# Dot products and value-row sums shifted into the V stage, and a share of V's low parts given to GpSimd

**Trace summary.** How to read it: one execution, slowest core, us unless ns; L and a number is a source line. 1 busy time by engine, 2 the same in 40 slices (tenths; PEclk the granted TensorE clock), 3 DMA queues, 4 the chain that set the end, 5 groups by cost and what they waited for, 6 DMA issues and landing times.

```text
span 1074.1 us, 21125 instructions
## 1 busy us (share of the span) xinstructions
PE 1044.7 (97%) x6858; PEld 914.0 (85%) x6858; DVE 851.2 (79%) x1997; ACT 518.2 (48%) x1101; POOL 579.7 (54%) x543
## 2 busy tenths in 40 slices
PE   5999989989999999999999999999999999999997
PEld 3785685469999999999999999998888888888785
DVE  6916878627999999599999999736777777777767
ACT  3241135125555555654554444455555555555553
POOL 4992431136789999999999999780111111110000
PEclk9999999989999999999999999999999999999998
DMA  7340735254445555676666666558977777775552
GB/s 268 102 158 1 226 85 160 79 176 138 138 150 186 192 179 183 204 232 205 214 211 213 206 209 215 168 207 278 331 268 247 268 253 252 261 263 195 180 192 103
DMA packets 73791, 209.32 MB, mean 195 GB/s; under 512 B 11072, under 2 KB 20416, under 8 KB 73616
## 3 DMA queue, kind: packets, MB, share of 16 engines
q1 hardware_dynamic: 64096, 175.06, 47.6%
q0 software_dynamic: 9216, 33.56, 10.9%
q10 hardware_dynamic: 432, 0.14, 0.1%
HBM read 202.23 MB, written 4.73 MB: 193 GB/s over the span
## 4 chain that ended last, share of the span: by engine, by line
PE 96%; DVE 2%; DMA 1%; issue 0%; ACT 0%; SPq 0%; DVEq 0%
PE bank L848 39%; PE bank L941 31%; PE bank L924 5%; PE bank L618 5%; PE bank L628 3%; PE bank L829 3%; PE bank L636 1%; PE bank L696 1%; PE bank L869 1%; PE bank L968 1%; PE bank L802 1%; PE bank L594 1%; PE bank L794 1%; PE bank L677 1%; PE bank L715 1%; PE bank L662 1%
## 5 line engine op out<-in xcount | busy, mean ns | idle before, releaser
L1001 ACT ACTIVATE parts<-raw 128x512 fp32r<-128x512 f32 x532 | 335.5, 632 | 372.5 <-PE bank L848 234.6
L1867 POOL TENSOR_TENSOR parts<-raw,parts 128x512 fp32r<-128x512 f32 x292 | 387.7, 1346 | 99.7 <-ACT parts L1001 93.1
L848 PE MATMUL bank<-xw,parts 128*128 128x256 f32 (+1 forms) x3456 | 435.6, 286 | 0.8 <-issue 0.8
L848 PEld LDWEIGHTS bank<-xw,parts 128*128 128x128 f32 x3456 | 422.4, 190 | 2.1 <-issue 2.1
L941 PE MATMUL bank<-parts,w_hi 128*128 128x512 f32 x992 | 305.8, 389 | 0.0
L1744 DVE TENSOR_TENSOR parts<-raw,parts 128x512 fp32r<-128x512 f32 x248 | 168.2, 691 | 86.9 <-ACT parts L1001 83.8
L941 PEld LDWEIGHTS bank<-parts,w_hi 128*128 128x128 f32 x992 | 185.9, 188 | 39.7 <-DVE parts L1744 0.8
L941 PE MATMUL bank<-parts,w_lo 128*128 128x512 f32 x496 | 193.0, 389 | 0.0
L1902 POOL DMA_INDIRECT v_got<-in_blocks,row_u x32 | 37.3, 1166 | 204.5 <-DVE acc_s L1737 188.6
L941 PEld LDWEIGHTS bank<-parts,w_lo 128*128 128x128 f32 x496 | 93.1, 188 | 19.4
L1675 DVE TENSOR_SCALAR hot_g<-bank,idx_t 128x128 f32<-128x128 f32 x256 | 101.4, 396 | 0.0
(11 more groups left out here) (325 smaller groups left out, 1054.5 us busy)
## 6 DMA issues: line engine op xcount, KB each, us to landing
raw<-in_blocks SPq DMA_DIRECT2D x272, 512.0 KB, 3.4
w_ring<-in_w_in SPq DMA_DIRECT2D x5, 2048.0 KB, 8.6
w_ring<-in_w_out SPq DMA_DIRECT2D x2, 2048.0 KB, 8.4
s_samp<-in_state SPq DMA_DIRECT2D x8, 256.0 KB, 6.2
rows_ln<-in_rows SPq DMA_DIRECT2D x4, 512.0 KB, 6.5
out_hg_sample<-s_samp SPq DMA_DIRECT2D x8, 256.0 KB, 3.8
wglu<-in_w_glu SPq DMA_DIRECT2D x1, 1024.0 KB, 5.3
rows_emb<-in_rows SPq DMA_DIRECT2D x2, 512.0 KB, 5.6
```

The source lines that it names most:

```text
L848: last = mm(b[:, 0:cols], w[:, a, :], xw[:, x, c, 0:cols], start=(c == 0 and (a, x) == (0, 0)), stop=(c == DC - 1 and a == 1))
L1001: A(parts[:, q % 4, 0, :], raw[:, (s + 2) % 4, (q % 2) * 512:(q % 2 + 1) * 512], ACT.Copy).then_inc(hi_ready, 1)
L1867: G.tensor_tensor(parts[:, q % 4, 1, :], raw[:, (q // 2 + 2) % 4, (q % 2) * 512:(q % 2 + 1) * 512], parts[:, q % 4, 0, :].bitcast(F32), AL ...
```

**Old kernel.**

- time, median of 3 runs: 1074.26 us (1073.9 to 1075.44)
- the profiled execution's own time, its span: 1075.88 us, 1074.1 us
- TensorE busy, and its share of the chain that ended last: 1044.7 us (97%), 96%
- VectorE, GpSimd, ScalarE busy: 851.2 us (79%), 579.7 us (54%), 518.2 us (48%)
- U block products (L848) on the chain: 39%
- V block products (L941) on the chain: 31%
- one-hot products (L924) on the chain: 5%
- granted TensorE clock, mean: 0.994

**Reference program.**

```python
def block(xt):                       # PEER: xt are normalized tokens
    q = jnp.dot(xt, w_q).reshape(PEER_BLOCK, PEER_HEADS, 2, PEER_DHALF)
    s = jnp.einsum('thcd,hcnd->thcn', q, keys)
    s1, i1 = lax.top_k(s[:, :, 0], PEER_TOPK)
    s2, i2 = lax.top_k(s[:, :, 1], PEER_TOPK)
    ...
    e = (... * PEER_NKEYS + ...)     # numbers of the chosen experts
    g = jax.nn.softmax(sc, axis=-1)
    a = jax.nn.gelu(jnp.einsum('thkd,td->thk', u_tab[e].astype(F32), xt))
    return jnp.einsum('thk,thkd->td', g * a, v_tab[e].astype(F32))
```

**Change tried.** The dot products 0 to 15 stay in the group stage, now one every fourth group; dot products 16 to 31 and the U fetches 18 to 31 are done in V blocks 2 to 32, one every second block. The gelu of the dot products and its product with the gate move behind them. The V rows are fetched from V block 33 on, and added at every second block from block 36 to 98 (before, every third block from 8 to 101). In V blocks 2 to 123, GpSimd makes the low part of the second half, VectorE that of the first; both wait for the other's previous one, so that the count of `lo_ready` stays in order.

```diff
+DOTS_U = 16
+DOT_AT = 2
+ADD_AT = DOT_AT + 2 * (NG - DOTS_U) + 2
...
@@ ScalarE
-            act.wait_ge(dotted, NG)
-            A(a_s[:, :], a_s[:, :], ACT.Gelu_apprx_tanh).then_inc(act_s, 1)
...
-            with act.Fori(0, SUM_AT // 4 + 1, 1) as i:
+            with act.Fori(0, ADD_AT // 4 - 1, 1) as i:
+                v_round(i)
+            act.wait_ge(dotted, NG)
+            A(a_s[:, :], a_s[:, :], ACT.Gelu_apprx_tanh).then_inc(act_s, 1)
+            with act.Fori(ADD_AT // 4 - 1, SUM_AT // 4 + 1, 1) as i:
                 v_round(i)
@@ VectorE
-                if g % 2 == 0:
-                    dot(g // 2)
+                if g % 4 == 0:
+                    dot(g // 4)
...
-            dve.wait_ge(act_s, 1)
-            V.tensor_tensor(c_s[:, :], a_s[:, :], g_s[:, :], ALU.mult).then_inc(c_ready, 1)
...
-            dve.wait_ge(c_ready, 1)
...
             for n in range(2, NK):
-                for half in range(2):
+                dve.wait_ge(lo_ready, V_HALF + 2 * n)
+                for half in range(1 if n < TAIL else 2):
                     dve.wait_ge(hi_ready, V_HALF + 2 * n + half + 1)
                     V.tensor_tensor(v_parts(n, half, 1), raw[:, (n + 2) % 4, half * 512:half * 512 + 512],
                                     v_parts(n, half, 0).bitcast(F32), ALU.subtract).then_inc(lo_ready, 1)
                 w_low(n)
-                if n % 3 == 2 and 0 <= n // 3 - 2 < NG:
-                    add_row(n // 3 - 2)
+                if n % 2 == DOT_AT % 2 and DOTS_U <= DOTS_U + (n - DOT_AT) // 2 < NG:
+                    dot(DOTS_U + (n - DOT_AT) // 2)
+                if n == ADD_AT:
+                    dve.wait_ge(act_s, 1)
+                    V.tensor_tensor(c_s[:, :], a_s[:, :], g_s[:, :], ALU.mult).then_inc(c_ready, 1)
+                    dve.wait_ge(c_ready, 1)
+                if n % 2 == ADD_AT % 2 and 0 <= (n - ADD_AT) // 2 < NG:
+                    add_row((n - ADD_AT) // 2)
@@ GpSimd
-                k = 2 + (b - G_FIRST) // 2
-                if b % 2 == 1 and k < NG:
+                k = 2 + (b - G_FIRST) // 4
+                if b % 4 == 1 and k < DOTS_U + 2:
                     fetch_u(k)
...
-            pool.wait_ge(dotted, NG)
-            for k in range(NG):
-                if k == 3:
-                    pool.wait_ge(parts_used, V_HALF + 4)
+
+            def fetch_v(k):
+
+                if k == 0:
+                    pool.wait_ge(dotted, NG)
                 if k >= 4:
                     pool.wait_ge(v_added, k - 3)
                 G.indirect_dma_start(v_got[k % 4][:, :], None, rows_v_all,
                                      bass.IndirectOffsetOnAxis(ap=row_u[:, 1, k:k + 1], axis=0)
                                      ).then_inc(v_row[k % 4], 16)
+
+            pool.wait_ge(parts_used, V_HALF + 4)
+            for n in range(2, TAIL):
+                pool.wait_ge(hi_ready, V_HALF + 2 * n + 2)
+                pool.wait_ge(lo_ready, V_HALF + 2 * n + 1)
+                G.tensor_tensor(v_parts(n, 1, 1), raw[:, (n + 2) % 4, 512:1024],
+                                v_parts(n, 1, 0).bitcast(F32), ALU.subtract).then_inc(lo_ready, 1)
+                k = DOTS_U + 2 + (n - DOT_AT) // 2
+                if n % 2 != DOT_AT % 2 and k < NG:
+                    fetch_u(k)
+                if ADD_AT - 3 <= n <= ADD_AT:
+                    fetch_v(n - ADD_AT + 3)
+                k = 4 + (n - ADD_AT) // 2
+                if n % 2 != ADD_AT % 2 and 4 <= k < NG:
+                    fetch_v(k)
```

**Forecast.** The prediction took TensorE to bound every stretch the change touches. Zero for the group stage and a 0.7 us gain at V block 2 gave 1074.3 - 0.7 = 1073.6 us, range 1071.5 to 1077.5 us.

**After the run.** The kernel now needs 3.0% more time.

The changed kernel takes 1106.42 us (median of 4 runs, 1105.64 to 1108.1) against 1074.85 us for the kernel before beside it: a ratio of 1.0296, 95% interval 1.0282 to 1.031. It is 31.6 us slower. The profiled execution took 1108.1 us with a span of 1106.3 us, at a granted clock of 0.995 (before 0.994).

A forecast was written before the change was run, and what follows sets the result against it.

The forecast's parts named there:

- Both fit: V, per two blocks: GpSimd's new work of 4.4 us and VectorE's of 3.7 us each fit in TensorE's 5.4 us.
- The evidence it rested on: U blocks: GpSimd made both halves' low parts, busy for 78 of 80 us, and TensorE did not stall.
- The fetch: V, one per two blocks: 1.72 us of GpSimd's 4.4 us of new work.
- The buffer of two blocks: V: the two-block buffer should hide GpSimd's slower subtraction; no cost was added for it.
- The expected gain of 0.7 us: Start of V: block 2, begun after blocks 0 and 1 are used, waits for one low part of 0.69 us less.
- Taking dot products out of the group stage: Group stage: removing 16 dot products of 1.44 us, 23 us in all, gains zero on the chain.
- The rival named, transfers at 290 GB/s: V blocks 2 to 92: denser row fetches hold blocks back by 3.5%, 8.5 us, giving 1082 us; slower overall had 0.24.

**Why the prediction was wrong.**

**The cause of the slowdown.** The change gave GpSimd subtractions that read SBUF, beside a VectorE whose instructions in V read two operands from SBUF, and these two kinds do not run at the same time. The addition of a V row rose from 1.28 to 2.99 us, and the low weights from 0.42 to as much as 2.25 us. Because each engine also waited for the other's previous low part, their work became one chain: 6.06 us for two V blocks with an addition, and 6.40 us with a dot product, against 5.44 us of TensorE. For 28 pairs with an added row and a fetch and 14 with a dot product and a fetch that makes 28 x 0.62 + 14 x 0.96 = 30.8 us, of 31.6 us measured.

**What shows it.** With the subtractions back on VectorE and all the rest of the change left in, the kernel took 1076.0 us. With idle subtractions added to the kernel before, whose result nobody waits for, it took 1136.1 us; with memsets that keep GpSimd as busy but read nothing, 1075.7 us. With the running sum in PSUM, the additions took 1.5 us, side by side with a subtraction. This agrees with the Trainium skill, page "SBUF — State Buffer", section "Who interferes with whom": a VectorE instruction with two SBUF inputs contends with a GpSimd instruction that reads SBUF, not with one that only writes. The same page of the Trainium skill, section "Summary: rules for kernel authors", says that the second one to issue waits until the first has finished. The trace agrees where the subtraction came first: with the fetches left out it began at 849.27 and the addition at 849.37 us, which took 2.32 us. It does not agree where a fetch ran before the subtraction: in the changed kernel the addition began at 851.54 us, 0.60 us ahead of the subtraction by the record, and still ended only 1.09 us after the subtraction had ended.

**The step that failed: "Both fit".** The prediction summed each engine's work by itself, 4.4 us of GpSimd and 3.7 us of VectorE in 5.4 us of TensorE, and let them overlap. They exclude each other: 3.1 us of VectorE and 2.6 us of two subtractions are already 5.7 us, which is what a pair took (5.68 us) once the waiting for each other's low parts was taken out; the kernel then took 1090.3 us. So the order of the low parts cost the other half, 16.1 us.

**The evidence it rested on was of another kind.** GpSimd's subtractions ran for 78 of 80 us in the U blocks without holding anybody up. But the one-hot, gate and apply instructions of VectorE there read one operand from PSUM. Where they did meet a two-operand instruction, the trace of the kernel before already showed it: the dot product's mean of 1441 ns hid durations from 1215 to 2995 ns (min/median/max):

```profile
L1699 DVE CUSTOM_DVE_ANT_0 u_got<-u_got,x_samples x32: 1215/1414/2995, 456.0 to 688.4; 128x1024 f32<-128x1024 f32 x32
```

**The fetch was priced as GpSimd time alone.** In its place between two subtractions it put the second one off until 0.60 us after VectorE's addition had begun, and the addition still ended only behind it. With the fetches left out and everything else kept, the kernel took 1078.5 us, although the additions were still 2.3 us long. So in the changed kernel three things came together, the subtraction, the fetch and the mutual order, and taking out any one gave back half of the loss or more. The order is not needed for a loss, though: the idle subtractions, for which nobody waits, cost 61 us beside a VectorE that makes both low parts.

**The buffer of two blocks did not hide it**, against what the prediction held, since the chain was slower than TensorE in each of these 42 pairs; a buffer hides a delay, not a lower rate.

**The expected gain of 0.7 us did not exist.** The prediction held that V block 2 waits until blocks 0 and 1 are used. The count that it waits for has a lead of four half blocks, so that wait is over when U ends. The trace of the kernel before shows the first low part of block 2 at 718.9 us, while block 0 was still being multiplied, and its first matmul, without a gap, at 722.0 us.

**What held.** Taking dot products out of the group stage was worth nothing: 344 matmuls in 40 us before and after. The rival named, transfers at 290 GB/s, was not the cause: the same fetches without GpSimd's subtractions ran at 274 GB/s in V, and the kernel was 1.3 us slower. A small share of it may stand behind what the repaired versions kept: with neither engine waiting for the other's low parts, ScalarE waited 3.7 to 4.2 us for one block load near 770 us, and in the last of these versions (1082.7 us, all additions and moved dot products with one operand in PSUM) TensorE lost 4.3 us there.

**What to carry to other kernels.**

Before work is given to GpSimd beside a busy VectorE, look at where the operands lie: if GpSimd's instruction reads SBUF and VectorE's read two operands from it, add their times instead of overlapping them, and look at the longest duration of a line, not only its mean. A wait in turn between two engines makes one chain of them, whose length per round must be compared with the engine that sets the pace. An instruction that can overlap helps only where it stands beside the other engine's work: behind a blocked one, in the same queue, it does not (1095.5 us there, 1083.5 us with the additions moved beside the subtraction).

**What the runs showed of the hardware that was not expected.**

- Both sides are stretched: with the idle subtractions VectorE's low part rose from 691 to 1034 ns and GpSimd's subtraction took 1702 ns on average, where one of the same shape took 1346 in the U blocks before.
- An indirect fetch on GpSimd took 1.40 us in V of the changed kernel, where it began 0.1 us after VectorE's subtraction had started, and 0.97 us in the version where neither engine waits for the other's low part, where it began 0.06 us before one. Which part of the fetch and of VectorE's instruction wait for each other was not separated.
- By the record the standstill can begin before the subtraction does. In the changed kernel a low weight of 0.42 us began at 726.57, 0.63 us before the fetch ended at 727.20 us, and took 2.25 us, until 0.30 us after the subtraction behind the fetch. With VectorE making both low parts, a low part that began half-way through a fetch (850.36, fetch from 849.92 to 850.86 us) took its usual 0.69 us. Whether the end of the fetch or the start of the subtraction in the record explains this stays open.
- Three memsets in a row on GpSimd, 1.6 us for each of V blocks 2 to 123, left the time as it was (ratio 1.0005).
